# The cache copies of a decode step: from the queue of loads to GpSimd's queue, in 1 MB pieces

**Profiler page.** The page is one execution under the profiler, slowest core; times in us unless marked ns, Lnnn a source line. Parts: engine busy times, 40 slices in busy tenths (PEclk is TensorE's granted clock), DMA queues, the critical chain, the costliest instruction groups (busy, mean ns, idle before and its releaser), DMA issues.

```text
span 1449.3 us, 16480 instructions
## 1 busy us (share of the span) xinstructions
PE 1274.4 (88%) x6397; PEld 530.7 (37%) x6397; DVE 479.3 (33%) x1020; ACT 238.5 (16%) x467; POOL 67.2 (5%) x69
## 2 busy tenths in 40 slices
PE   7985978899779799999999899899998999989996
PEld 4352333347554433333333333333332333333332
DVE  2038989631413523122221231213212222123124
ACT  2135343220221111100010011011010001001102
POOL 1010000002202400000000000000000000000000
PEclk9985988799999699999999999999999999999999
DMA  9979698799989999999999999999999999999993
GB/s 352 360 257 365 252 384 349 290 352 377 339 311 391 336 395 430 427 428 426 427 429 430 429 427 429 430 428 428 428 428 430 428 427 428 430 429 427 428 428 141
DMA packets 51212, 562.83 MB, mean 388 GB/s; under 512 B 6501, under 2 KB 8645, under 8 KB 20349
## 3 DMA queue, kind: packets, MB, share of 16 engines
q1 hardware_dynamic: 49589, 557.16, 94.1%
q0 software_dynamic: 1584, 5.13, 0.9%
HBM read 556.15 MB, written 73.28 MB: 434 GB/s over the span
## 4 chain that ended last, share of the span: by engine, by line
DMA 49%; PE 38%; DVE 10%; issue 1%; ACT 1%; SPq 0%; DVEq 0%
DMA wide<-in_w_gate_up 48%; PE bank L1816 11%; PE bank L1511 3%; PE bank L1400 3%; PE bank L1532 3%; PE bank L1845 2%; PE bank L1554 2%; PE bank L1618 2%; DVE small L1120 2%; DVE wide L1117 1%; PE bank L1416 1%; DMA wide<-in_cache_mem_k 1%; PE bank L1669 1%; DVE wide L1118 1%; PE bank L1798 1%
## 5 line engine op out<-in xcount | busy, mean ns | idle before, releaser
L1816 PE MATMUL bank<-wide,att 128*64 128x512 f32 x2048 | 463.7, 596 | 60.5 <-DMA wide<-in_w_gate_up 60.3
L1816 PEld LDWEIGHTS bank<-wide,att 128*64 128x64 f32 x2048 | 139.1, 136 | 365.1 <-issue 228.0
L1845 PE MATMUL bank<-slim,att 128*64 128x512 f32 x1024 | 226.8, 595 | 0.0
L1322 DVE TENSOR_SCALAR att<-bank 128x512 f32<-128x512 f32 x32 | 22.1, 691 | 471.4 <-PE bank L1816 471.4
L1845 PEld LDWEIGHTS bank<-slim,att 128*64 128x64 f32 x1024 | 70.6, 137 | 152.2 <-issue 149.2
L1301 DVE TENSOR_TENSOR x<-x,bank 128x512 f32<-128x512 f32 x68 | 46.6, 685 | 233.0 <-PE bank L1798 226.4
L920 ACT ACTIVATE att<-att 128x512 f32<-128x512 f32 x32 | 20.2, 630 | 520.0 <-DVE att L1322 520.0
L1798 PE MATMUL bank<-tb,att 128*128 128x512 f32 (+1 forms) x192 | 84.7, 611 | 1.8 <-issue 1.3
L929 ACT ACTIVATE tb<-bank 64x512 f32<-64x512 f32 x64 | 37.8, 591 | 234.1 <-PE bank L1845 233.7
L1532 PE MATMUL bank<-slim,ta 128*128 128x512 f32 x128 | 58.2, 608 | 0.0
L1120 DVE TENSOR_REDUCE small<-wide 128x24 f32<-128x1536 f32 x32 | 56.1, 1753 | 1.1
(11 more groups left out here) (271 smaller groups left out, 1131.8 us busy)
## 6 DMA issues: line engine op xcount, KB each, us to landing
wide<-in_w_gate_up SPq DMA_DIRECT2D x128, 2048.0 KB, 25.5
slim<-in_w_down SPq DMA_DIRECT2D x64, 2048.0 KB, 22.0
out_k_win_sample<-in_cache_k_win SPq DMA_DIRECT2D x16, 2044.0 KB, 24.3
out_v_win_sample<-in_cache_v_win SPq DMA_DIRECT2D x16, 2044.0 KB, 29.0
wide<-in_cache_k_win SPq DMA_DIRECT2D x16, 1024.0 KB, 9.6
wide<-in_cache_v_win SPq DMA_DIRECT2D x16, 1024.0 KB, 6.8
wide<-in_w_in SPq DMA_DIRECT2D x8, 1024.0 KB, 14.8
wide<-in_cache_mem_k SPq DMA_DIRECT2D x8, 1024.0 KB, 19.7
```

Of the source, the lines that this page charges most:

```text
L1816: ins = M(bk[half[h], :], rows[:, k, :], wide[:, k, c:c + 512], start=False, stop=k == KC - 1)
L1845: ins = M(bank_y[half[h], :], aT[:, f % 4, f // 4, :], slim[:, f, 512 * h:512 * h + 512], start=f == 0, stop=f == KC - 1)
```

**Old kernel.**

- time, median of 3 runs: 1448.44 us (1447.27 to 1450.13)
- profiled execution: time, span: 1451.07 us, 1449.3 us
- PE, DVE, ACT, POOL busy: 88%, 33%, 16%, 5% of the span
- moved by DMA: 562.83 MB, mean 388 GB/s
- chain that ended last: DMA 49% (`w_gate_up` alone 48%), PE 38%, DVE 10%

**Computes.**

```python
h = rmsnorm(x)                                   # mixer: q, k, v, u from one projection
x += concat(dilated_window_attention(q, k, v),   # samples read a cache of 2048 rows each
            multi_scale_pooling(u)) @ w_out
x += cross_attention(rmsnorm(x), mem_k, mem_v)   # samples read cached memory keys and values
x += top_4_of_32_experts(rmsnorm(x))             # gate_up 1024x2048, down 1024x1024 each, f32
y = rmsnorm(x)
...
k_all = concat([cache_k_win, k], axis=1)         # 8 samples x (2048 + 4) rows x 512
k_win_sample = k_all[:, 4:]                      # an output: the old cache moved on by 4 rows
v_win_sample = v_all[:, 4:]
```

**Modification.** The copies leave SyncE's queue. They become 64 pieces of 1 MB (16 rows of 65,408 bytes each), issued by GpSimd on its own queue. Two semaphores take turns: before a piece is issued, GpSimd waits until the piece two before it has landed. The pieces stand at fixed places of GpSimd's program: 12 once the second chunk of `w_in` has landed, 3 behind the stores of the bias table, 3 behind the pooling state's stores, 2 for each sample (16), 12 behind the store of `mem_v_prompt`, 8 behind the split of the expert biases, and the remaining 10 behind the last split of the routed rows. In the diff lines that are only "..." stand for what is left out.

```diff
-        COPIES = [7, 2, 1, 1, 1, 1, 1, 1, 2, 5, 2, 2, 6]
...
-        stored = {n: sem(f"stored_{n}") for n in ("copies", "kv", "pool", "mk", "mv", "y")}
+        stored = {n: sem(f"stored_{n}") for n in ("kv", "pool", "mk", "mv", "y")}
+        moved_in = [sem("moved_in0"), sem("moved_in1")]
...
-                for h in range(2):
-                    pieces.append(tuple(ap.rearrange("s h d -> (s h d)").rearrange("(c a n) -> c a n", c=2, a=32)[h]
+                for h in range(4):
+                    pieces.append(tuple(ap.rearrange("s h d -> (s h d)").rearrange("(c a n) -> c a n", c=4, a=16)[h]
...
         @block.sync
...
-            def copy(n):
-                for _ in range(n):
-                    dst, src = pieces.pop(0)
-                    sp.dma_start(dst, src).then_inc(stored["copies"], 16)
...
             load(sp, "mem", hn[:, 0:2, :], i["mem_prompt"][0].rearrange("(t p) d -> p t d", p=P))
-            copy(3)
...
             load(sp, "toep", bias, skew)
-            copy(COPIES.pop(0) - 3)
...
             window(kwin[1], i["cache_k_win"], 1, k_in[1])
-            copy(COPIES.pop(0))
...
                 if b in ROUND_AT:
                     slim_round(ROUND_AT[b])
-                else:
-                    copy(COPIES.pop(0))
...
                 window(vwin, i["cache_v_win"], b, v_in)
-            copy(COPIES.pop(0))
...
                 cache_mem(cmem[b], "cache_mem_k", b, ck_in[b])
-            copy(COPIES.pop(0))
             slim_round(3)
...
                 cache_mem(cmem[b - 4], "cache_mem_k", b, ck_in[b - 4])
-                if b == 5:
-                    copy(COPIES.pop(0))
...
             slim_round(4)
-            copy(COPIES.pop(0))
...
             load(sp, "wr", wr, i["w_router"][0].rearrange("(p k) n -> p k n", k=KC))
-            copy(COPIES.pop(0))
...
                     sp.dma_start(wide[:, 2 * c:2 * c + 2, :], gate_up(0, c)).then_inc(wide_in[2 * c], 16)
-                copy(COPIES.pop(0))
...
-            sp.wait_ge(stored["copies"], 16 * 4 * DEC_B)
+            sp.wait_ge(moved_in[0], 16 * 4 * DEC_B)
+            sp.wait_ge(moved_in[1], 16 * 4 * DEC_B)
...
         @block.gpsimd
...
+            moved = [0]
+
+            def copies(n):
+
+                for _ in range(n):
+                    lane = moved_in[moved[0] % 2]
+                    if moved[0] > 1:
+                        pool.wait_ge(lane, 16 * (moved[0] // 2))
+                    dst, src = pieces.pop(0)
+                    pool.dma_start(dst, src).then_inc(lane, 16)
+                    moved[0] += 1
+
+            pool.wait_ge(wide_in[1], 16)
+            copies(12)
             for h in range(HEADS):
                 read_out(pool, "toep", h)
             pool.dma_start(toep_dram[:, 0:5, :], toep_sb[0]).then_inc(toep_out, 16)
             pool.dma_start(toep_dram[:, 5:8, :], toep_sb[1]).then_inc(toep_out, 16)
+            copies(3)
...
             pool.dma_start(o["pool_sample"][0, :, STATE - DEC_T:STATE, :], hn[0:NS, 2, 512:1024]).then_inc(stored["pool"], 16)
+            copies(3)
             for b in range(DEC_B):
                 pool.wait_ge(scored, b + 1)
                 nc.gpsimd.partition_all_reduce(gm, mx, P, bass.bass_isa.ReduceOp.max).then_inc(gmax, 1)
+                copies(1)
                 pool.wait_ge(zpart, b + 1)
                 nc.gpsimd.partition_all_reduce(zz, zs, P, bass.bass_isa.ReduceOp.add).then_inc(zall, 1)
+                copies(1)
...
             pool.dma_start(o["mem_v_prompt"][0, 0].rearrange("(t p) h d -> p t (h d)", p=P), mv[:, :, :]).then_inc(stored["mv"], 16)
 
+            copies(12)
             for s in range(3):
                 pool.wait_ge(loaded[f"braw{s}"], 16)
...
             nc.gpsimd.tensor_copy(parts[64:96, :], braw[64:96, :]).then_inc(parts_in, 1)
 
+            copies(8)
             pool.wait_ge(parts_in, 1)
...
                 pool.wait_ge(hparts_in, 2 + h)
+            copies(len(pieces))
             pool.wait_ge(stored["kv"], 64)
```

More of the change, by code:

```diff
@@ L599, in _ @@
             step0()
-            copy(len(pieces))
             with sp.Fori(1, EXPERTS) as e:
```

**Forecast.** The prediction took the kernel to be bound by its loads from the first expert matmul at 508 us, with DMA full at 428 GB/s. Its sum was 1448.4 - 8 - 1.5 + 4, about 1443 us, range 1428 to 1463 us.

**Outcome.** New time over old: 1.034, so slower.

The kernel became slower: 1496.3 us as the median of 4 runs (1491.89 to 1502.76) against 1447.86 us before (1446.25 to 1450.13, 4 runs). The ratio is 1.034, with a 95% interval of 1.030 to 1.038.

What follows compares the result with a forecast made beforehand.

Steps and rivals of the forecast that it cites:

- the first twelve pieces beside w_in: At the kernel's start: these copies compete with w_in, which TensorE reads slowly enough; nothing counted for them.
- a stall of w_in: At the start: would add to the slower side; no size given.
- 13.0 us of waiting for cache_mem_k: Load at 371.84 us, before the experts: with SyncE's queued copies gone, wait falls to 4 to 5 us, about 8 less.
- The sample loop: DMA engines busy only 0.63 there, so held by compute; unblocked value windows may give 1 or 2 us more.
- the ten late pieces: After GpSimd's last split: 10.5 MB, 24.5 us at 428 GB/s, mostly fitting before the first freed chunk; 4 us spill.
- The rival: Before the experts: late pieces get little room, cost nearly 24.5 us, 8 us gained: about 1464 us; slower by over 0.2%: 0.36.

**Why the prediction was wrong.**

I forecast 1443 us, a gain of some 5 us, and the kernel took 1496.3 us, 48 us more than before. What failed was the assumption that copies on a queue of their own cost the early loads nothing.

**The main cause.** The copies run on a second queue, and while two of their pieces are outstanding they take more than half of the DMA engines from whatever loads are asked for at the same time: 55.7% against 45.1% from 15 to 60 us, where the loads of SyncE moved 7.70 MB in 45 us. In the kernel before, the copies stood in the same queue as the loads, at fixed places behind those that were wanted first. Three runs show that this is what costs. With 1 MB pieces but left in SyncE's queue the kernel took 1446.6 us, as before; with the second queue held to one outstanding piece, at 33.0% of the engines in that stretch, 1481.8 us; with the first twelve pieces held back until w_in had landed, twelve later ones until w_xq had, and the last ten issued earlier 1468.9 us. The loss sits at places that can be named: 14.1 us up to the first use of w_xv (w_in's slowest chunk landed 42.9 us after its issue and not 21.8, and a key window is on the chain of work that set the end), 2.6 us in the sample loop up to w_xq, 15.0 us while w_xq is used, and 10.4 us in the stretch of the experts.

**Nothing was counted for the first twelve pieces beside w_in, "which TensorE reads slowly enough".** This step failed, and it came first in time. No share of the engines was worked out for the loads. The stream took 55.7% to the loads' 45.1%, TensorE waited 5.9 us for w_in where it had not waited before, its matmuls with w_in took 4.7 us longer in all (the granted clock was 0.72 of full speed around the wait, from 44 to 56 us, and not 1.00), and it was through with the prompt's two passes over w_in 11.3 us later (81.97 us and not 70.65). The prediction named a stall of w_in as a way to a slower end, but gave it no term of the sum, and it has no term at all for the twelve pieces beside w_xq or for those beside w_xv and the windows. The w_xq term is the largest of all: 15.0 us, of which 11.5 are TensorE's wait for w_xq and 3.5 slower matmuls around it. This is the largest omission: the prediction counted how many copies were outstanding only for cache_mem_k, where it helped.

**13.0 us of waiting for cache_mem_k were read off the chain, and about 8 of them counted as gained.** The direction was right: in the kernel after, TensorE does not wait for cache_mem_k in that place. The size was a misreading. A row of the chain for a load lasts from its issue to its landing; TensorE worked during most of it. TensorE's waits from 362 to 400 us in the kernel before (us in total, times, longest):

```profile
PE bank L1629 <- DVE att L1172: 5.3, 1, 5.3
PE bank L1606 <- DMA wide<-in_cache_mem_k: 3.4, 1, 3.4
```

So at most some 3.4 us were to be had, and in the corresponding stretch of the kernel after (393 to 430 us) the wait for VectorE is 9.1 us:

```profile
PE bank L1633 <- DVE att L1176: 9.1, 1, 9.1
```

From the last w_xq start to the experts 1.2 us were gained, not 8.

**The sample loop, with the DMA engines busy 0.63 of the time, was taken as held by compute, and earlier value windows were to give 1 or 2 us.** The 0.63 was that of one stretch of 36 us; the three stretches behind it, up to 290 us, had 0.97, 0.83 and 0.75, so there was less room than that. The loop became longer. A value window took a median of 9.3 us to land and not 6.8, and ScalarE waited 14.6 us for them and not 5.1. The key windows, asked for when the samples' pieces are running too, took a median of 13.4 us to land and not 9.6, and stand on the chain twice. From the first to the last matmul with w_xv it is 128.7 us now and 125.8 before.

**Of the ten late pieces, 24.5 us of the engines' time, most was to fit in ahead of the first freed chunk of the experts' weights; 4 us were counted.** The mechanism was right, the term too small by 6 us: the stretch of the experts became 10.4 us longer, and with the ten pieces issued earlier it was back to 918.7 us from 927.8. I reckoned with 428 GB/s for the pieces alone. With two outstanding and the loads beside them the ten took 34 us from the first issue to the last, and from 523 to 565 us they held 64.9% of the engines to the loads' 30.0%. The gap that I counted on is real but lies earlier: from 492 to 523 us the DMA share was 0.37, since GpSimd could issue nothing before its last split was done. Two readings behind this term were off as well: in the kernel before, 490.80 us is the start of that last split and not its end (491.56), and the first expert matmul starts at 501.7 us; 508.36 is only the first that stands on the chain. And the experts were not bound by their loads from there on: up to 626.85 us that chain ran over TensorE and VectorE. In the kernel after, it waits for w_gate_up from 550.72 us on, 19 us behind the first expert matmul and not 125 us.

**The rival.** The strongest way to a slower end that I named, late pieces at their full 24.5 us with the 8 us gained, gave 1464 us. It took the right side and the wrong cause: 30.5 of the 40.9 us between the two traces were lost ahead of the experts.

**The turns of the queues.** With packets of some 7.3 KB and not 32.7 KB the stream's share from 15 to 60 us fell from 55.7% to 42.0%. The Trainium skill, "DMA: Bandwidth & Descriptors", section "Queues, rings and completion order", says that each of the 16 engines takes turns between the queues that have work, a packet at a time. The trace agrees in kind with that rule: the share fell with the size of the packets. It is no proof of it, as no run shows that the packets which the profile counts are the packets of that rule, and the same run changed how the copies step through memory. The same page, "Issuing engines are not separate DMA queues", says that transfers issued by several engines interleave on the same 16 DMA engines, so that issuing from more of them saves issue time only; here the second queue brought no bandwidth either (404 GB/s from 15 to 60 us in the kernel after, 396 in the one before), and the fixed order between copies and loads was gone.

**What to carry to other kernels.**

A filler stream on a queue of its own had no lower rank than the loads in this kernel: it took its share for as long as it had pieces outstanding (55.7% of the engines with two, 33.0% with one). With the same 1 MB pieces in the loads' own queue, behind the loads that matter, the kernel took 1446.6 us and not 1496.3; what the copies cost even there was not measured, as no run leaves them out. If it must have its own queue, its places have to follow what the other queue is asked for, and moving it off one load only pays if no other awaited load stands where it goes: with the last ten pieces issued earlier, the experts' stretch became 9 us shorter and the way to it some 24 us longer. A load's row on the chain lasts from issue to landing, so what its removal can give is the engine's wait for it in that stretch (here 3.4 us of 13.0).

**What the runs showed of the hardware.**

- The share of the second queue went with the number of pieces outstanding: 33.0% of the engines with one, 55.7% with two, of 1 MB in packets of 32.7 KB, against loads in rows of 4 and 8 KB (15 to 60 us).
- It was lower with smaller packets as well: 42.0% with 144 packets of some 7.3 KB to a piece, made of every fourth row, while both queues together fell from 404 to 351 GB/s. Rows of 8176 bytes that lay side by side went out as the same 32 packets as rows of 65,408 bytes.
- Halving the pieces from 2 MB to 1 MB on one hardware queue cost nothing: 1446.6 us (ratio 0.998, 0.996 to 0.999).
- A wait of TensorE for a load cost more than its length: 11.5 us of waiting for w_xq came with 3.5 us of longer matmuls (mean 433 and not 407 ns), and the granted clock was 0.57 of full speed from 347 to 362 us, where TensorE was busy 3.1 of 15 us.
